# Values per head in halves, f32 keys for five blocks, no mask for empty places, and softplus sums of the last four tiles in hi and lo

### What is the reference?

```python
def stick_breaking_attention(q, k, v):
    ...
    for start, end in zip(starts, ends):
        ...
        z = jnp.einsum("bhqd,bhkd->bhqk", qb, kb) * scale
        mask = jnp.arange(end)[None, :] < jnp.arange(start, end)[:, None]
        log_keep = jnp.where(mask, jax.nn.log_sigmoid(-z), 0.0)
        between = lax.cumsum(log_keep, axis=3, reverse=True) - log_keep
        a = jnp.where(mask, jnp.exp(jax.nn.log_sigmoid(z) + between), 0.0)
        outs.append(jnp.einsum("bhqk,bhkd->bhqd", a, v[:, :, :end].astype(jnp.float32)))

def reference(x, meta_tokens, g_mix, w_in, w_conv, w_pool, pool_scale, w_out,
              g_mlp, w_up, w_down, g_final):
    ...
        u = rms_norm(h, g_mix[i]) @ w_in[i]
        c_b, c_c, c_x, p_in, q, k, v = jnp.split(u, SPLITS, axis=-1)
        y_conv = c_b * causal_dwconv(c_c * c_x, w_conv[i])
        y_pool = multiscale_pool(p_in, w_pool[i], pool_scale[i])
        y_attn = stick_breaking_attention(to_heads(q), to_heads(k), to_heads(v))
        ...
        h = h + jnp.concatenate([y_conv, y_pool, y_attn], axis=-1) @ w_out[i]
        m = rms_norm(h, g_mlp[i]) @ w_up[i]
        h = h + jnp.square(jax.nn.relu(m)) @ w_down[i]
    return rms_norm(h, g_final)[:, N_META:]
```

### What was edited?

Four things are done. `weigh` takes the two heads of a pair apart: each matmul with 128 value columns becomes two, each with the 64 value columns of one head, half of the weights' columns (every other run of 16), and its own half of the output partitions. The keys of blocks 3 to 7 stay in one f32 tile with no hi and lo, VectorE writes them there itself, and `logits` takes one f32 matmul in place of three f32r ones for them, with an f32 copy of the queries; the cuts of the key projection move from 352, 352, 336 columns to 400, 320, 320. The mask for empty places goes, with its matmuls. In tiles 10 to 13 (the last four of the second group) softplus and the carry of later blocks are split in hi and lo on VectorE, as the first group's are, and `suffix_sums` takes two f32r matmuls in place of one f32.

```diff
-    K_CUTS = [(0, 352), (352, 352), (704, 336)]
+    K_CUTS = [(0, K_SPLIT), (K_SPLIT, 320), (K_SPLIT + 320, 320)]
...
-    WHOLE_FROM = NT
+    WHOLE_TILES = range(NT, 10)
+
+    def split(t):
+        return t not in WHOLE_TILES
+    def halved(u):
+        return UNITS[u][0] == "k" and UNITS[u][2] == 0
...
             for u in units_in(-1):
-                split_k(u)
+                if halved(u):
+                    split_k(u)
...
                 dve.wait_ge(proj_ready, u + 1)
-                if k_rank(u) >= 2:
-                    dve.wait_ge(k_lo_made, k_rank(u) - 1)
-                nc.vector.tensor_tensor(kf[:, k_rank(u) % 2, 0:w], psum[:, u % 2, 0:w], r_row[:, c0:c0 + w],
-                                        ALU.mult).then_inc(proj_free, 1)
+                if halved(u):
+                    if k_rank(u) >= 2:
+                        dve.wait_ge(k_lo_made, k_rank(u) - 1)
+                    dst = kf[:, k_rank(u) % 2, 0:w]
+                else:
+                    dst = k_tail[p][:, c0 - K_SPLIT:c0 - K_SPLIT + w]
+                nc.vector.tensor_tensor(dst, psum[:, u % 2, 0:w], r_row[:, c0:c0 + w], ALU.mult).then_inc(proj_free, 1)
...
-                if t >= WHOLE_FROM:
+                if not split(t):
                     return
...
                 nc.vector.tensor_tensor(s_parts[1], v, s_parts[0].bitcast(F32), ALU.subtract).then_inc(sp_split, 1)
-                if t:
-                    o = 2 * OWN * (TILES[t][0] + 1)
-                    sums = later[:, t % 2, :, o:PW]
-                    dve.wait_ge(later_added, t)
+                if t % NT:
+                    o = 2 * OWN * (TILES[t % NT][0] + 1)
+                    sums = later[:, t % NT % 2, :, o:PW]
+                    dve.wait_ge(later_added, t // NT * (NT - 1) + t % NT)
                     dve.wait_ge(s_ready, t)
...
-                begun = pad(t) is not None
-                if begun:
-                    pe.wait_ge(pad_made, 3)
-                    r = trows(t)
-                    nc.tensor.matmul(psum[0:r, bank, 0:cols(t)], pad(t), ones_bf[0:r, 0:cols(t)], start=True, stop=False,
-                                     skip_group_check=True)
+                begun = False
...
                         qc = slice(PW - width(b), PW)
+                        if b >= WHOLE_KEYS:
+                            ks = slice(keys(b).start - K_SPLIT, keys(b).stop - K_SPLIT)
+                            ins = nc.tensor.matmul(z, k_tail[p][:, ks], q_tail[:, p, Q_WHOLE - width(b):], start=False, stop=True,
+                                                   skip_group_check=True)
+                            continue
                         for i, (kk, q) in enumerate(((0, q_hi), (0, q_lo), (1, q_hi))):
...
-                        ins = nc.tensor.matmul(psum[:, Y_BANK, (a + 1) * PW - width(b):(a + 1) * PW],
-                                               v_all[0:rows(b), b + 1, p * P:(p + 1) * P], piece(a_buf[:, t % 2, :], t, b, a),
-                                               start=(t % NT == 0 and b == TILES[0][0] and a == 0), stop=(b < 0),
-                                               skip_group_check=True)
+                        y = psum[:, Y_BANK, (a + 1) * PW - width(b):(a + 1) * PW].rearrange("p (c j t) -> p j c t", j=2, t=OWN)
+                        weight = piece(a_buf[:, t % 2, :], t, b, a).rearrange("p (c j t) -> p j c t", j=2, t=OWN)
+                        for j in range(2):
+                            ins = nc.tensor.matmul(y[HD * j:HD * (j + 1), j], v_all[0:rows(b), b + 1, p * P + HD * j:p * P + HD * (j + 1)],
+                                                   weight[:, j], start=(t % NT == 0 and b == TILES[0][0] and a == 0), stop=(b < 0),
+                                                   skip_group_check=True)
```

More of the change, by code:

```diff
@@ L65 @@
 CW = 1024
+WHOLE_KEYS = 3
+K_SPLIT = N_META + P * WHOLE_KEYS
+Q_WHOLE = PW - 2 * OWN * WHOLE_KEYS
 HEAD_X = 272
@@ L72 @@
 ROW_OWN, ROW_META, ROWS = NB, NB + 1, NB + 2
-G_MIX, G_MLP, SCALE, TAPS, PAD0, PADM, NVEC = 0, 8, 16, 18, 24, 25, 26
+G_MIX, G_MLP, SCALE, TAPS, NVEC = 0, 8, 16, 18, 24
 def chunk_of(kind, f, j):
@@ L99, in trunk @@
     RB = region(LP * 4)
-    KF = region(2 * 352 * 4)
+    KF = region(2 * K_SPLIT * 4)
     RING = region(3 * 2 * CW * 4)
@@ L122, in trunk @@
     diag_lo = at("diag_lo", [P, LP], F32R, KR + 4096 + LP * 4)
-    k_hl = [at(f"k_hl{p}", [P, 2, LP], F32R, KR + p * 2 * LP * 4) for p in range(PAIRS)]
+    k_hl = [at(f"k_hl{p}", [P, 2, K_SPLIT], F32R, KR + p * KHALF) for p in range(PAIRS)]
+    k_tail = [at(f"k_tail{p}", [P, LP - K_SPLIT], F32, KR + p * KHALF + 2 * K_SPLIT * 4) for p in range(PAIRS)]
+    Q_AT_END = KR + 3 * KHALF + 2 * K_SPLIT * 4 + (LP - K_SPLIT) * 4
+    q_tail = at("q_tail", [P, PAIRS, Q_WHOLE], F32, Q_AT_END)
     q_hi = at("q_hi", [P, PAIRS, PW], F32R, QR)
@@ L128, in trunk @@
     x_tok = at("x_tok", [P, D], F32, RB)
-    kf = at("kf", [P, 2, 352], F32, KF)
+    kf = at("kf", [P, 2, K_SPLIT], F32, KF)
     ones = at("ones", [P, P], F32, KF)
@@ L205, in trunk @@
     stats = const("stats", [P, 16], F32)
-    pad_bf = const("pad_bf", [P, 2, P], BF16)
-    ones_bf = const("ones_bf", [P, BANK], BF16)
     assert cursor[0] <= nc.sbuf_usable_end, (cursor[0], nc.sbuf_usable_end)
@@ L257, in trunk, with splits_to, carries_to @@
     SLOTS = 2 * NT
-    WHOLE_FROM = NT
+    WHOLE_TILES = range(NT, 10)
+    def split(t):
+        return t not in WHOLE_TILES
+    def splits_to(t):
+        return sum(split(i) for i in range(t + 1))
+    def carries_to(t):
+        return sum(split(i) and i % NT > 0 for i in range(t + 1))
     def first(b):
@@ L279, in trows @@
         return rows(TILES[t % NT][-1])
-    def pad(t):
-        b = TILES[t % NT][-1]
-        return None if b > 0 else pad_bf[0:rows(b), 0 if b == 0 else 1, 0:rows(b)]
     def piece(view, t, b, a):
@@ L310, in chunk_unit @@
         return {"pool": POOL_AT, "k": K_AT}[kind] + i if kind in ("pool", "k") else CONV_AT + u - UNIT_CONV
+    def halved(u):
+        return UNITS[u][0] == "k" and UNITS[u][2] == 0
     def k_rank(u):
-        return sum(UNITS[i][0] == "k" for i in range(u))
+        return sum(halved(i) for i in range(u))
     def last_unit(n):
@@ L359, in trunk @@
         v_ready, v_saved = sem("v_ready"), sem("v_saved")
-        q_part, q_saved, q_turned, q_hi_made, q_lo_made = (
-            sem("q_part"), sem("q_saved"), sem("q_turned"), sem("q_hi_made"), sem("q_lo_made"))
+        q_part, q_saved, q_turned, q_hi_made, q_lo_made, q_tail_made = (
+            sem("q_part"), sem("q_saved"), sem("q_turned"), sem("q_hi_made"), sem("q_lo_made"), sem("q_tail_made"))
         proj_ready, proj_free, k_hi_made, k_lo_made = sem("proj_ready"), sem("proj_free"), sem("k_hi_made"), sem("k_lo_made")
         pooled_made, mixed_split = sem("pooled_made"), sem("mixed_split")
-        pad_made = sem("pad_made")
         z_ready, abs_made, exp_made, ln_made, sp_made, sp_split = (
@@ L478, in _ @@
                 nc.gpsimd.memset(q[:].bitcast(F32), 0.0).then_inc(consts_made, 1)
+            pool.wait_ge(x_lo_done, len(X_PARTS))
+            nc.gpsimd.memset(q_tail[:], 0.0).then_inc(consts_made, 1)
             def split_k(u):
@@ L488, in _ @@
             for u in range(UNIT_ATTN):
-                if UNITS[u][0] == "k":
+                if halved(u):
                     split_k(u)
             for u in units_in(-1):
-                split_k(u)
+                if halved(u):
+                    split_k(u)
             def add_later(t):
@@ L597, in queries_hi @@
                 act.wait_ge(q_turned, 1)
-                act.wait_ge(consts_made, 10)
+                act.wait_ge(consts_made, 11)
                 for j in range(2):
                     r = slice(HD * j, HD * (j + 1))
+                    nc.scalar.activation(q_tail[r, :, :].rearrange("p a (b t) -> p a b t", t=2 * OWN)[..., j * OWN:(j + 1) * OWN],
+                                         psum[r, 4, :].rearrange("p (a b t) -> p a b t", a=PAIRS, b=NB)[:, :, WHOLE_KEYS:, :],
+                                         ACT.Copy, scale=HD ** -0.5).then_inc(q_tail_made, 1)
                     nc.scalar.activation(q_hi[r, :, :].rearrange("p a (b t) -> p (a b) t", b=NB)[:, :, j * OWN:(j + 1) * OWN],
@@ L609, in _ @@
                     queries_hi()
-                if UNITS[u][0] == "k":
+                if halved(u):
                     k_high(u)
             for u in units_in(-1):
-                k_high(u)
+                if halved(u):
+                    k_high(u)
             nc.scalar.preload_act_table_set("natural_log_exp_and_others")
@@ L619, in soft @@
                 b = t - Z_RING
-                if b >= WHOLE_FROM:
+                if b >= 0 and split(b):
+                    act.wait_ge(sp_split, splits_to(b))
+                elif b >= 0:
                     act.wait_ge(s_ready, b + 1)
-                elif b >= 0:
-                    act.wait_ge(sp_split, b + 1)
                 if b >= 0:
@@ L758, in _ @@
```

(32 more changed lines are left out.)

### What did one profiled run look like?

How to read it: one execution, slowest core, us unless ns; L and a number is a source line. 1 busy time by engine, 2 the same in 40 slices (tenths; PEclk the granted TensorE clock), 3 DMA queues, 4 the chain that set the end, 5 groups by cost and what they waited for, 6 DMA issues and landing times.

```text
span 282.3 us, 3876 instructions; the slowest of 8 cores (279.0 to 282.3 us)
## 1 busy us (share of the span) xinstructions
PE 271.0 (96%) x1424; PEld 227.7 (81%) x1424; DVE 187.7 (66%) x255; ACT 177.3 (63%) x250; POOL 32.0 (11%) x49
## 2 busy tenths in 40 slices
PE   6699999999999999999999999999999999999991
PEld 2588888679999999999988875678888888888870
DVE  3367516166832333567997866799999887988883
ACT  3476867665222271347475775768998697787862
POOL 6000000010023232224214230000000000000000
PEclk9999999999999989999999999999999999999998
DMA  6999999079702110022500199999999999999801
GB/s 145 304 330 317 350 293 346 33 181 301 264 0 74 34 43 2 0 74 91 210 0 2 46 322 304 341 343 340 292 286 333 333 344 346 323 295 351 310 8 74
DMA packets 17074, 59.18 MB, mean 210 GB/s; under 512 B 2320, under 2 KB 2448, under 8 KB 17056
## 3 DMA queue, kind: packets, MB, share of 16 engines
q1 hardware_dynamic: 17056, 58.94, 64.3%
HBM read 58.41 MB, written 0.52 MB: 209 GB/s over the span
## 4 chain that ended last, share of the span: by engine, by line
PE 82%; DMA 10%; DVE 3%; ACT 3%; issue 1%; ACTq 0%; DVEq 0%
PE psum L1111 19%; PE psum L1012 14%; PE psum L1255 14%; PE psum L1278 9%; DMA raw<-w_all 6%; PE psum L1140 5%; PE psum L1183 4%; PE psum L1106 3%; PE psum L1154 3%; DMA x_raw<-xt 3%; PE psum L1201 2%; PE psum L1060 2%; PE psum L1171 2%; DVE rc_lo L728 2%; PE psum L1044 1%; PE psum L1107 1%
## 5 line engine op out<-in xcount | busy, mean ns | idle before, releaser
L728 DVE TENSOR_TENSOR rc_lo<-raw,rc_hi 128x1024 fp32r<-128x1024 f32 x49 | 57.3, 1219 | 8.0 <-ACT rc_hi L538 7.8
L728 DVE TENSOR_TENSOR rb_lo<-raw,rb_hi 128x1024 fp32r<-128x1024 f32 x39 | 47.0, 1225 | 19.5 <-ACT rb_hi L538 19.0
L1111 PE MATMUL psum<-xt_hl,rb_hi 128*128 128x352 f32 (+2 forms) x224 | 52.6, 321 | 0.3 <-DVE kf L805 0.3
L538 ACT ACTIVATE rc_hi<-raw 128x1024 fp32r<-128x1024 f32 x49 | 49.1, 1050 | 3.3 <-DMA raw<-w_all 3.0
L538 ACT ACTIVATE rb_hi<-raw 128x1024 fp32r<-128x1024 f32 x39 | 40.2, 1053 | 12.7 <-PE psum L1111 9.5
L1111 PEld LDWEIGHTS psum<-xt_hl,rb_hi 128*128 128x128 f32 x224 | 38.6, 191 | 0.5 <-issue 0.4
L1012 PE MATMUL psum<-wv_hi,xt_hl 128*128 128x512 f32 x112 | 35.1, 393 | 0.7 <-DVE xt_hl L745 0.7
L1111 PE MATMUL psum<-xt_hl,rb_lo 128*128 128x352 f32 (+2 forms) x112 | 35.6, 318 | 0.0
L1012 PEld LDWEIGHTS psum<-wv_hi,xt_hl 128*128 128x128 f32 x112 | 21.1, 188 | 5.8 <-issue 1.1
L1012 PE MATMUL psum<-wv_lo,xt_hl 128*128 128x512 f32 x56 | 22.0, 392 | 0.0
L1111 PEld LDWEIGHTS psum<-xt_hl,rb_lo 128*128 128x128 f32 x112 | 21.3, 190 | 0.0
(11 more groups left out here) (197 smaller groups left out, 530.7 us busy)
## 6 DMA issues: line engine op xcount, KB each, us to landing
raw<-w_all SPq DMA_DIRECT2D x91, 512.0 KB, 13.9
row<-x_rows SPq DMA_DIRECT2D x9, 512.0 KB, 6.8
x_raw<-xt SPq DMA_DIRECT2D x7, 520.0 KB, 12.2
x_tok<-x_rows SPq DMA_DIRECT2D x1, 512.0 KB, 5.0
g_final_b<-g_final SPq DMA_DIRECT2D x1, 512.0 KB, 12.5
out<-o_buf SPq DMA_DIRECT2D x2, 256.0 KB, 2.2
head<-head SPq DMA_DIRECT2D x1, 396.0 KB, 3.2
x_raw<-xt SPq DMA_DIRECT2D x1, 256.0 KB, 6.2
```

The costliest lines, as they stand in the source:

```text
L538: nc.scalar.activation(parts(n)[0], raw[raw_slot(n)][:], ACT.Copy).then_inc(hi_done, 1)
L728: nc.vector.tensor_tensor(lo, raw[raw_slot(n)][:], hi.bitcast(F32), ALU.subtract).then_inc(lo_done, 1)
L1111: ins = nc.tensor.matmul(dst, w, x, start=(k == 0 and i == 0), stop=(k == KT - 1 and i == len(passes) - 1))
```

### How fast was the old version?

| | before |
|---|---|
| median of 3 runs | 283.65 us (283.32 to 285.12) |
| profiled execution, its own time | 284.05 us |
| its span, slowest core (all: 279.0 to 282.3) | 282.3 us |
| TensorE matmul busy | 271.0 us (96%), 1424 instructions |
| VectorE, ScalarE, GpSimd busy | 187.7, 177.3, 32.0 us |
| share of the last chain: PE, DMA, DVE, ACT | 82%, 10%, 3%, 3% |
| DMA 100 to 158 us, then 162 to 190 us | idle but for one burst, then 327 GB/s |
| DMA 190 to 220, 220 to 250, 250 to 270 us | 315, 331, 298 GB/s |
| VectorE busy from 160 to 170, from 190 to 220 us | 7.28 of 10, 27.91 of 30 us |
| matmuls of the mask for empty places (L1128) | 4, 377 to 390 ns each |

### What was expected?

TensorE was taken to bound 100 to 180 us, the weight stream mattering as much afterwards. Of about 7 us shed, 2.2 + 0.8 + 0.8 = 3.8 us precede the stream's restart: end 3.6 us sooner, 280.0 us, range 277.0 to 283.5 us.

### Faster or slower?

Run time went up by 0.7%.

| | before | with the change |
|---|---|---|
| median | 283.84 us (13 runs) | 285.67 us (285.03 to 287.16, 13 runs) |
| ratio to before | | 1.007, 95% interval 1.0049 to 1.0092 |
| profiled execution: span of the slowest core | 282.3 us | 283.9 us |

The account below looks back on a forecast made before the run.

Parts of the forecast that it names:

- They add about 8 us to VectorE... I count nothing for them: Last four tiles, after the weight stream restarts: about 8 us more on VectorE, busy 7.28 of 10 us; nothing counted.
- The sums of the last tiles, 2.7 us: Last four tiles: carry sums of 3,520 columns in hi and lo, 0.35 against 0.65 us per 384, save 2.7 us.
- Logits and masks: Late blocks' logits: 20 f32 products save 2.2 us; dropping four empty-place mask matmuls saves 1.0 us, 0.8 before the restart.
- The values in halves: Products with the values: shorter 64-column loads and some overlap of halves save 1.5 of some 10 us, 0.8 before the restart.
- Not all of it reaches the end: Whole kernel: TensorE sheds about 7 us, of which 3.8 us comes before the weight stream restarts; end 3.6 us sooner.
- The way to the other side: Halves neither overlap nor load faster, about 4 us over both groups; VectorE late in the last tiles: 284.5 us.

### Why was the prediction wrong?

I forecast 280.0 us, 1.3% faster, and measured was 285.67 us against 283.84 us, 0.7% slower. The main cause is one of the four parts of the change: hi and lo for softplus and carry in the last four attention tiles. It puts four more VectorE operations into each of those tiles, VectorE then sets their pace, TensorE waits for it, and its granted clock drops to the lower level, 1.2 GHz, behind the waits. With that part alone put back to one f32 matmul, the stretch from the last projection to the MLP takes 22.58 us in place of 29.82 us (before: 23.32 us), and the kernel took 280.45, 279.25 and 281.31 us.

- **"They add about 8 us to VectorE... I count nothing for them": the step that failed.** I saw the load, and that VectorE was busy 7.28 of 10 us there, but put its price at nil, on the ground that the weight stream sets the end. The load should have been laid against the length of a slot, the work of one attention tile. With f32 sums TensorE goes through these slots in 3.3 to 3.8 us; VectorE has softplus (0.5 to 0.7 us), the new operations (2.1 to 3.0 us) and, in three of the four slots, splits of features or of weights besides (2.3 to 3.6 us), and it worked from 155 to 176 us without a wait. The 8 us were right for the operations by themselves; they measured 10.45 us, 2.5 us of it where GpSimd added at the same time. The two engines also form a circle in the code (the carry of a tile is split only after the sums of the tile before, and TensorE waits for it ahead of the next), but since VectorE never waited, no run shows a price of the circle itself. The part costs 7.2 us on the slowest core, by the stretches of 29.82 and 22.58 us. Placed on the kernel before by itself it made 289.69 us, ratio 1.0159, so it was not the other parts' haste that made it late.
- **The clock is a part of that cost.** Behind waits of 1.44 and 1.90 us with little work between, the granted clock was 0.57 from 164 to 168 us, and behind waits of 0.73 and 0.43 us it was 0.54 from 174 to 181 us, so much of the output projection ran at near half its pace. With the waits filled by matmuls of no use, the clock stayed full and the stretch shrank by 2.4 us on the slowest core; the other 4.9 us are VectorE's pace. On four of the eight cores the clock fell only once, in the early slots, and cost nothing (27.4 to 27.5 us with and without the filling). The prediction had no term for the clock.
- **"The sums of the last tiles, 2.7 us": right as a saving of TensorE.** TensorE did not wait for the sums of block 0 (tile 12), and they took 0.95 us in place of 1.70 us (f32, in the kernel with that part put back), just the 0.75 us that 960 of the 3,520 columns should bring. The saved time was lost in the waits of the other three tiles.
- **Logits and masks: the mechanism was right.** The five late blocks of the first group took 2.73 us, from 99.69 to 102.42 us, where they took 3.77 us: 0.10 us for each product, 2.1 us for all 20, where I had 2.2 us. With the f32 keys and the missing mask alone, the stretch from the first logits to the last projection took 54.82 us on every core. In the kernel before it took 57.39 us on six cores, so both parts bring 2.6 us there, where I had forecast 3.0 us. On the slowest core it took 58.99 us, but 1.6 us of that is a clock that had fallen on two of the eight cores (0.83 from 100 to 110 us); I had no term for that either.
- **The values in halves: right in size.** I had 1.5 us, and taking them whole again costs 1.55 us up to the MLP, on every core. The gain sits in the first tile of a group (0.84 us for 1.28 us) and in the meta tile (0.58 us for 1.05 us); for block 4 the halves gained nothing. I had named shorter loads and overlap. A load of 64 columns is recorded with 0.14 us where one of 128 takes 0.19 us, and in the meta tile the 512 moving columns take 1.1 ns each, where f32 sums take 1.77 ns (1.70 us for 960 columns), so there the halves overlap. No run parts the two grounds. The Trainium skill, "TensorE: Matmul & The Clock Gate", Part 3 on packing small matmuls, says that matmuls whose outputs start at different partition groups run at the same time in different columns of the array. This trace agrees in the meta tiles, nearly to a factor of two (0.58 us for 1.05 us), while for block 4 it shows no gain.
- **"Not all of it reaches the end": true only of some cores.** With the harmful part taken back, the slowest core reaches the MLP 5.7 us sooner (5.0 us up to the last projection, 1.6 us of it the clock just named, and 0.7 us behind), and the MLP takes 1.4 us longer there. That leaves 4.4 us; the three times lie 2.2 to 4.7 us below the kernel before. On four of the eight cores of that execution, and on seven of eight when the kernel ran again, the MLP took 100.35 to 100.55 us, within 0.5 us of before, so of the 4.1 us that TensorE sheds there up to the MLP 3.8 us arrived (180.8 us from the first logits to the end before, 177.0 us now). What makes the weights late on the others is not shown.

So three of four parts did about what the rows said, and the fourth turned the sign. That 280 us fits a kernel of those three is in part luck: part of what the slowest core gained was the fallen clock, which no term had. The way to the other side that I named had VectorE late in the last tiles, but only beside halves that fail, and at 284.5 us.

### What carries over to other kernels?

An operation moved from the fullest engine to another is paid in the slot where it lands: add up that engine's work for the slot, with all that is already in its queue, and lay it against the slot's new, shorter length, before calling it hidden. If the two engines also hand over to each other within a slot, late work turns into waits, and on TensorE waits of one or two microseconds in a row can be paid twice, once as idle time and once as a lower clock behind them. Compare all cores before pricing the clock: here the same instructions lost 2.4 us to it on two cores, 1.6 us on two more and nothing on four. A change of several parts is worth running without each part in turn: here two parts by themselves, the f32 keys and the missing mask, were worth 1.1% (ratio 0.9891), and the last part hid it.

### What did the runs show of the hardware?

VectorE's subtraction of two SBUF tiles took twice its time and more while GpSimd added into `later`. In the changed kernel, VectorE:

```profile
165.02 1.68 DVE L924 TENSOR_TENSOR sp_lo<-sp,sp_hi 128x512 fp32r<-128x512 f32 x1
...
171.08 0.68 DVE L924 TENSOR_TENSOR sp_lo<-sp,sp_hi 16x512 fp32r<-16x512 f32 x1
```

and GpSimd:

```profile
164.88 1.28 POOL L531 TENSOR_TENSOR later<-later,sp 128x512 f32<-128x512 f32 x1 [2.37 <-PE psum L1194]
```

The first subtraction ends 0.54 us after GpSimd's addition, the second had GpSimd idle beside it. In the kernel with hi and lo in the last tiles alone the order was the other way round for the same tile, and there GpSimd paid, and VectorE's next operation, a cast that reads `later`:

```profile
168.62 0.69 DVE L912 TENSOR_TENSOR sp_lo<-sp,sp_hi 128x512 fp32r<-128x512 f32 x1
169.23 1.47 DVE L918 CAST l_hi<-later 128x448 fp32r<-128x448 f32 x1
```

```profile
168.78 1.68 POOL L523 TENSOR_TENSOR later<-later,sp 128x512 f32<-128x512 f32 x1 [2.67 <-PE psum L1180]
```

GpSimd's addition of this width takes 1.29 us with VectorE idle beside it (in the kernel before), and the cast 0.38 us in the changed kernel. Over tiles 10, 11 and 12 of the changed kernel this makes sp_lo 2.5 us longer (1.23, 1.43 and 1.68 us, where the same widths take 0.56, 0.62 and 0.69 us undisturbed), on the path that TensorE waited for. The Trainium skill, "SBUF — State Buffer", "Who interferes with whom", says that a VectorE instruction with two SBUF inputs and a GpSimd one that reads SBUF contend for ports that they share, and that these are locked: the order of issue decides which of the two blocks. Both orders here agree. No run took this contention away, so its share of the 4.9 us is not shown apart.

The same instructions met a different clock on different cores. In B of the changed kernel the granted clock fell on all eight cores. On the four where it fell once, 4 to 17 us after the start of B, B took 27.4 to 27.5 us, as with the waits filled; on the four where it fell a second time, 20 to 28 us after the start, B took 29.1 to 29.8 us. With hi and lo in the last tiles alone, two cores had only a late fall, 18 to 24 us after the start, and took 29.5 and 29.6 us, where four with only an early one took 28.0 to 28.1 us. So in these runs the late fall cost time, behind the waits for VectorE, and the early one, among them, did not.

The clock can also fall without idle time, and again not on every core. In the kernel before, TensorE ran f32r matmuls of 32 to 160 columns, 0.11 us each, with no gap; on two of eight cores the granted clock fell behind them (0.83 from 100 to 110 us on the slowest), and on six it stayed at 1.00. With hi and lo in the last tiles alone, which leaves these matmuls as they were, it fell on one of eight. With one f32 product in place of three it stayed at 1.00 there on all eight cores of all five profiles taken. Whether it is the narrow f32r matmuls that do it was not tried by itself.
